# Gate tiles and top-k rounds of the sample attention, spread over other steps

**Trace summary.** One profiled execution on the slowest core, in us unless ns is written; L12 is line 12 of the kernel. 1 busy time (PEld: TensorE's weight loads), 2 busy tenths in 40 slices (PEclk: granted clock), 3 DMA queues, 4 the chain that ended last, 5 costly groups with the idle time before them and its releaser, 6 DMA issues.

```text
span 2893.2 us, 32024 instructions
## 1 busy us (share of the span) xinstructions
PE 2642.7 (91%) x12900; PEld 1597.7 (55%) x12900; DVE 663.9 (23%) x1452; ACT 514.9 (18%) x1010; POOL 0.2 (0%) x4
## 2 busy tenths in 40 slices
PE   5999998997798899999969999999878979899997
PEld 3666554555565555555546665555555655455554
DVE  2111002024475421110021110100254754211101
ACT  2000002013443311000110000110235332300001
POOL 0000000000000000000000000000000000000000
PEclk8999999998999899999989999999999999999998
DMA  8555332351168531323275543324403694223231
GB/s 301 175 174 192 121 101 66 109 150 57 62 207 265 180 117 58 116 87 100 85 267 185 193 165 109 104 70 116 141 33 121 189 285 147 88 88 107 87 100 62
DMA packets 315597, 389.01 MB, mean 134 GB/s; under 512 B 33566, under 2 KB 269850, under 8 KB 315491
## 3 DMA queue, kind: packets, MB, share of 16 engines
q1 hardware_dynamic: 308418, 378.65, 39.6%
q10 hardware_dynamic: 7072, 8.87, 0.9%
HBM read 377.85 MB, written 9.62 MB: 134 GB/s over the span
## 4 chain that ended last, share of the span: by engine, by line
PE 85%; DMA 4%; ACT 4%; DVE 3%; SPq 2%; issue 1%; ACTq 0%; DVEq 0%
PE PS L556 29%; PE PS L597 16%; PE PS L631 11%; PE PS L653 8%; PE PS L843 3%; PE PS L853 3%; PE PS L576 3%; PE PS L534 2%; PE PS L800 2%; PE PS L770 2%; DMA RING<-w_ada 1%; DMA QKT<-cache_dsa_k 1%; PE PS L711 1%; PE PS L522 1%; PE PS L810 1%
## 5 line engine op out<-in xcount | busy, mean ns | idle before, releaser
L556 PE MATMUL PS<-H,RING 128*128 128x384 f32 x2560 | 843.0, 491 | 20.4 <-ACT H L914 20.4
L556 PEld LDWEIGHTS PS<-H,RING 128*128 128x128 f32 x2560 | 488.5, 192 | 360.9 <-issue 33.4
L597 PE MATMUL PS<-BIG,RING 128*128 128x384 f32 x1408 | 458.5, 489 | 9.3 <-DVE BIG L1226 9.3
L597 PEld LDWEIGHTS PS<-BIG,RING 128*128 128x128 f32 x1408 | 269.3, 191 | 198.2 <-issue 14.8
L631 PE MATMUL PS<-RING,H 128*128 128x384 f32 (+1 forms) x960 | 309.2, 486 | 6.8 <-ACT H L914 6.8
L653 PE MATMUL PS<-H,RING 128*128 128x384 f32 x768 | 257.5, 492 | 0.0
L631 PEld LDWEIGHTS PS<-RING,H 128*128 128x128 f32 x960 | 184.0, 192 | 132.2 <-issue 10.4
L1225 DVE TENSOR_TENSOR QR<-PS,QR 128x384 f32<-128x384 f32 x88 | 49.0, 557 | 838.3 <-ACT QR L922 838.3
L922 ACT ACTIVATE QR<-PS 128x384 f32<-128x384 f32 x88 | 43.1, 490 | 908.4 <-PE PS L556 825.3
L653 PEld LDWEIGHTS PS<-H,RING 128*128 128x128 f32 x768 | 145.1, 192 | 97.4 <-issue 6.0
L1181 DVE TENSOR_TENSOR QR<-QR,MOD 128x128 f32<-128x128 f32 x48 | 14.0, 292 | 537.9 <-ACT QR L931 537.9
(11 more groups left out here) (186 smaller groups left out, 1746.5 us busy)
## 6 DMA issues: line engine op xcount, KB each, us to landing
RING<-ffn_w_in SPq DMA_DIRECT2D x88, 1024.0 KB, 7.0
RING<-w_in SPq DMA_DIRECT2D x68, 768.0 KB, 6.1
QR<-w_ada SPq DMA_DIRECT2D x48, 1024.0 KB, 7.1
RING<-w_ada SPq DMA_DIRECT2D x24, 1024.0 KB, 7.4
RING<-ffn_w_out SPq DMA_DIRECT2D x32, 768.0 KB, 4.6
RING<-ffn_w_out SPq DMA_DIRECT2D x32, 640.0 KB, 5.7
QKT<-cache_sb_k SPq DMA_DIRECT2D x16, 768.0 KB, 6.8
QR<-cache_sb_v SPq DMA_DIRECT2D x16, 768.0 KB, 4.5
```

The costliest lines, as they stand in the source:

```text
L556: mm = pe.matmul(PS[:, 2 * jj + part, 0:T], w[:, k, part * 256 + jj * P:part * 256 + (jj + 1) * P], H[:, k, :], start=(k == 0), stop=(k == ...
L597: mm = pe.matmul(PS[:, m, 0:T], w[:, k, m * P:(m + 1) * P], HID[:, half * (NFF // 2) + k, :], start=(half == 0 and k == 0), stop=(half == ...
```

**Starting point.**

| | before |
|---|---|
| median of 3 runs | 2898.83 us (2898.41 to 2899.73) |
| profiled execution | 2894.99 us |
| its span | 2893.2 us |
| PE busy | 2642.7 us (91%) |
| DVE busy | 663.9 us (23%) |
| ACT busy | 514.9 us (18%) |
| gate tiles' matmuls (L653), both layers | 257.5 us, x768 |

**Reference program.**

```python
qkv_sb, qkv_fox, f_logit, qkv_dsa, q_idx, k_idx, w_idx, gate_logit = jnp.split(h @ w_in, offs, axis=-1)
...
isc = jnp.einsum('bqhk,bqh->bqk', jax.nn.relu(isc), wib.astype(jnp.float32)) * (IDX_HEADS ** -0.5)
isc = jnp.where(allowed[None], isc, -jnp.inf)
vals, idx = lax.top_k(isc, topk)
...
o_sb = stick_breaking_attention(q_sb, ks_sb, vs_sb, pos, k_pos)
o_fox = forgetting_attention(q_fox, ks_fox, vs_fox, g_all[:, -t:], g_all, pos, k_pos)
o_dsa = dsa_attention(q_dsa, ks_dsa, vs_dsa, q_idx, w_idx, ks_idx, pos, k_pos)
y = jnp.stack([o.reshape(b, t, MIX_W) for o in (o_sb, o_fox, o_dsa)], axis=2)
y = jnp.einsum('btnc,ncd->btnd', y, w_branch)
gates = jax.nn.sigmoid(gate_logit.reshape(b, t, N_BRANCH, D_MODEL))
merged = jnp.sum(gates * y, axis=2)
return merged @ w_out, new
```

**Change tried.** The nine gate tiles stand in steps 0, 1, 3, 5, 7, 10, 13, 16 and 19 in place of steps 0 to 8. The top-k's rounds are two in steps 0, 1, 3, 5, 7 and 10 and one in steps 2, 4, 6, 8 and 9, in place of two in each of steps 0 to 7 and one in step 8. The last unit of gate weights is loaded after step 4 in place of step 3, and the mask is stored two steps later.

```diff
--- before.py
+++ after.py
@@ -60,8 +60,8 @@
 
 GATES = [6, 8, 9]
 GATE_AT = [9, 10, 11, 12, 13, 14, 15]
-GATE_STEP = {s: GATE_AT[6] + s for s in range(9)}
-ROUND_STEP = {s: 2 for s in range(8)}
+GATE_STEP = dict(zip((0, 1, 3, 5, 7, 10, 13, 16, 19), range(15, 24)))
+ROUND_STEP = {0: 2, 1: 2, 2: 1, 3: 2, 4: 1, 5: 2, 6: 1, 7: 2, 8: 1, 9: 1, 10: 2}
 
 
 N_IN, N_OUT, N_PROJ, N_GATE, N_BRANCH, N_WOUT = 11, 8, 10, 8, 4, 2
@@ -466,9 +466,9 @@
                 settle(sp)
                 for s in range(NSTEP):
                     load_step(s)
-                    if s in (0, 3):
-                        gates(6 + s // 3)
-                    if s == NB + 2:
+                    if s in (0, 4):
+                        gates(6 + s // 4)
+                    if s == NB + 4:
                         sp.wait_ge(msk_ready, l * 3 + 3)
                         sp.dma_start(m_s, WKS).then_inc(msk_stored, 16)
 
@@ -1437,9 +1437,8 @@
                         link(reverse_product(ZS[0:96, 0:KEYS - 1], LS[0:96, 1:KEYS], ZERO[0:96, 1:KEYS]))
                         V.tensor_tensor(e[0:96, 0:KEYS - 1], e[0:96, 0:KEYS - 1], ZS[0:96, 0:KEYS - 1], ALU.mult).then_inc(ps_ready, 1)
                     if s in ROUND_STEP:
-                        choose_some(2 * s, ROUND_STEP[s])
-                    if s == NB:
-                        choose_some(2 * NB, 1)
+                        choose_some(sum(n for i, n in ROUND_STEP.items() if i < s), ROUND_STEP[s])
+                    if s == max(ROUND_STEP):
                         V.tensor_scalar(WKS, WKS, TAKEN / 2, NEG, ALU.is_gt, ALU.mult).then_inc(msk_ready, 1)
                     if s >= 1:
                         output_rows(s - 1)
```

**Predicted.** TensorE was taken to bound the first nine sample steps, a two-step keys-and-values loop steps 9 to 23. Per layer -13 + 12.6 - 2.5, about -3, so -6 us for two layers: 2893 us, 8 in 10 between 2881 and 2905.

**Effect.** The kernel now needs 0.68% more time.

| | before | after |
|---|---|---|
| median | 2899.28 us (4 runs, 2898.41 to 2901.13) | 2917.53 us (4 runs, 2915.85 to 2920.24) |
| ratio to before | 1 | 1.0068, 95% interval 1.0055 to 1.0081 |
| span of the profiled execution | 2893.2 us | 2918.4 us |
| first layer's sample attention | 192.7 us | 201.2 us |
| second layer's sample attention | 191.4 us | 208.1 us |

The kernel is 18 us slower. The two profiled executions lie further apart, 25.2 us, and the two sample attentions hold all of it: 8.5 us in the first layer and 16.7 in the second. (An attention is counted from the first turn of keys to the first matmul of the branch projection, both read from TensorE's timeline.)

The account below looks back on a forecast made before the run.

Parts of the forecast that it names:

- A pair of one bare and one gated step: Early steps: the keys' loop through the gated odd steps gives 15.5 to 16 us in place of 19.
- Four pairs give 12 to 14 us per layer: Steps 0 to 8: taking the tiles out of steps 2, 4, 6 and 8 saves 12 to 14 us per layer.
- the unfavourable case: Keys' loop does not shorten, gate weights delay early keys: early gain 10 us, return 13, time 2905 us.
- each gets two, so about 10.6 us comes back: Late steps: each tile lengthens one of two alternating loops by 5.3 us; two per loop return about 10.6 us.
- Plus 2 us where step 9 no longer hides the longer issue: Step 9: 2 us per layer comes back on top of the tiles' 10.6 us.
- TensorE idles less there, so its clock should rise ... 1 to 3 us less: Late steps: clock rises from 0.88 and spread transfers shorten the loop, 1 to 3 us less per layer.
- the sum's -2.9: Forecast per layer over the sample steps: -13 + 12.6 - 2.5, stated as about -3 us.

**Why the prediction was wrong.**

The main cause of the slowdown is the place of the tiles in the chain of a step. The late sample steps (9 to 23) were not short of TensorE but hung on a loop of two steps: the values end, the queue issues, the next keys land, they are turned, the values two steps on end. The change put four gate tiles of 5.33 us into these steps, each behind the turn of the keys and so inside this loop; the steps grew by 16.8 and 19.6 us in the two layers, while the early steps, rid of four tiles, gave 8.3 and 2.9. With nothing altered but the tile put ahead of the turn, in every step that has one, the kernel took 2893.12 us in place of 2917.53 (2918.72 when run again), 0.9982 of the kernel before; that one order is worth the whole loss of 18 us and more. How it pays is less simple than hiding a wait: of the 8.8 and 9.1 us that it took off the late steps of the two layers, 6.6 and 7.8 are work that ran at the higher clock, and 2.2 and 1.3 are idle time hidden. The other cause is the order of loads, and it overlaps with the first: with the last gate weights issued behind the keys instead of ahead of them, the kernel took 2902.91 us.

Two steps of the forecast failed: that every pair of early steps would gain like the first (7.4 us per layer too much), and that a higher clock and shorter loads would give time back in the late steps (5 us). Two terms were somewhat too small. Point by point, with the two profiled executions, where the forecast was -3 us per layer and the trace shows +8.5 and +16.7, mean +12.6:

- What bounds the stage was read rightly: TensorE in steps 0 to 8, the loop of keys behind them. A pair of one bare and one gated step (without and with a gate tile), forecast at 15.5 to 16 us with VectorE's round of the top-k in it, took 15.7, and the rounds themselves cost nothing: with them spread and the tiles left where they were, 2897.99 us against 2898.42.
- "Four pairs give 12 to 14 us per layer": 8.3 and 2.9 us measured. This step failed, as it took every pair to be like the first. The weights ahead of step 7's keys had been seen and were left to the unfavourable case: they made TensorE wait 4.09 us in step 5 and then run at half clock, and that pair took 22.0 us in place of 15.7. With the weights behind the keys the early steps gave 13.6 and 14.1 us. Of the second layer's shortfall 4.3 us is a wait in step 3, whose cause is open (below).
- The four late tiles lie in two loops of steps, "each gets two, so about 10.6 us comes back": with these tiles cut from 5.33 to 0.81 us, the late steps fell by 10.1 and 11.9 us for 18.1 us left out, 0.61 of it; for whole tiles that is an estimate of 0.61 x 21.3 = 13 us. That tiles come out as time here was right; the term was 2.4 us too small. The two loops are not independent, since both run on one TensorE in the order of the steps: with all four late tiles in one loop the kernel took 2924.26 us, 5.5 more and not 21.
- "Plus 2 us where step 9 no longer hides the longer issue": step 9 took 8.3 and 6.5 us in place of 4.7, so 2.7 us on the mean.
- "TensorE idles less there, so its clock should rise ... 1 to 3 us less": this step failed outright. The waits before the turn remained, up to 3.1 us, and after such a wait turn and values took 2.82 and 2.50 us in place of 1.53 and 1.42; the granted clock of the late steps was 0.89 and 0.86, no higher than before (0.88 and 0.90). 18.2 us of return less 13 less 2.7 leaves 2.5 us lost where 2.5 were to be gained. Of these 2.5 the clock itself accounts for 1.0: TensorE was busy 97.6 and 99.5 us, without the tiles' 21.3 that is 76.2 and 78.2, against 77.0 and 75.5 before. The rest is not assigned. Only with the tile ahead of the turn did the clock rise, to 0.95 and 0.94.
- The unfavourable case (loop not shortened, weights ahead of the keys) named both mechanisms and priced them at 2905 us; they cost 2917.53. The misses per layer, 7.4 us early and 8.1 late, add up to 15.5, the distance between the sum's -2.9 and +12.6.

Open: in the second layer of the kernel after, in both of its traces, step 3 waits 1.2 to 1.3 us for its keys and runs its tile at half clock, 4.3 us in all; in the traces with the late tiles cut, the weights moved or the late tiles in one loop it does not. Its cause is not shown, and a part of what these kernels gained belongs to it. The late steps with the weights behind the keys took 123.1 and 121.4 us against 119.3 and 120.7; why they gave a little of the gain back was not followed up. Why the clock stayed up with the tile ahead of the turn, behind waits as long as those that were followed by half clock, is not shown either.

**What to carry to other kernels.**

Filler work hides a wait only if it stands ahead of the wait in the engine's own order; behind it, the same work is added to the chain. Even ahead of it the four late tiles here, 21.3 us per layer, hid only some 6 us of idle time, and the late steps stayed 8.0 and 10.5 us longer than without them. Before moving work from a full stage to an idle one, write down the loop that ends last in the idle stage and check on which side of its wait the work falls, and what else is issued ahead of the load that closes the loop. A wait of a few microseconds on TensorE can be paid again in the work behind it, so an average of idle time is neither room nor a coming gain in clock.

**What the runs showed of the hardware that was not expected.**

- How soon 768 KB of keys land depends on what was issued just before: right behind 768 KB of values 6.86 us, behind the same values and 1.5 MB of weights 9.75 us. In the late steps, with six small bias loads between values and keys, the landings in the chain of the kernel after range from 4.54 to 6.86 us.
- The half clock follows waits of quite different length, and not every one: behind a wait of 2.61 us, and one of 1.33 us in the kernel after's second layer (TensorE's clock there was 0.88 over the early steps), the turn took 2.82 us, the same as behind 4.09 us; behind 1.68 us it took 1.53, and with the tile ahead of the turn it took 1.53 even behind 2.74 us. A tile behind a turn at half clock took 5.46 to 7.06 us in place of 5.33.
